# Twelve and twelve modulation-weight chunks beside the first two groups of key products, in place of sixteen and eight

**Profile.** The page is one execution under the profiler, slowest core; times in us unless marked ns, Lnnn a source line. Parts: engine busy times, 40 slices in busy tenths (PEclk is TensorE's granted clock), DMA queues, the critical chain, the costliest instruction groups (busy, mean ns, idle before and its releaser), DMA issues.

```text
span 750.0 us, 11214 instructions; the slowest of 8 cores (741.3 to 750.0 us)
## 1 busy us (share of the span) xinstructions
PE 694.4 (93%) x4377; PEld 501.3 (67%) x4377; DVE 524.3 (70%) x812; ACT 385.2 (51%) x521; POOL 65.9 (9%) x72
## 2 busy tenths in 40 slices
PE   3688999999999999999989999989999899899995
PEld 2166788799888875465655655669999844555663
DVE  4356767774212145999699988877888876889886
ACT  2323323231212145756577776766666656757773
POOL 2071000000000030110210000002222000000000
PEclk9988999999999999999999999999999999999999
DMA  8999899983899499899999999995776899799994
GB/s 260 341 310 321 273 313 329 329 288 98 278 287 268 128 269 325 248 262 280 270 307 306 302 301 309 305 300 153 210 214 211 254 290 247 223 303 340 318 338 140
DMA packets 56838, 203.42 MB, mean 271 GB/s; under 512 B 6824, under 2 KB 7080, under 8 KB 56072
## 3 DMA queue, kind: packets, MB, share of 16 engines
q1 hardware_dynamic: 55056, 195.92, 84.3%
q0 software_dynamic: 1728, 6.78, 3.3%
HBM read 200.90 MB, written 1.77 MB: 270 GB/s over the span
## 4 chain that ended last, share of the span: by engine, by line
PE 44%; DVE 23%; DMA 19%; ACT 7%; issue 4%; SPq 2%; DVEq 0%; POOLq 0%; ACTq 0%; POOL 0%
PE bank L550 43%; DMA raw<-w_own 14%; DVE w_lo L1306 14%; DMA wide_slots<-w_ada 4%; ACT w_hi L1062 4%; DVE tmp L1605 1%; SPq L530 1%; ACT shrs L1062 1%; DVE ax_lo L1716 1%; ACT ax_hi L1062 1%; PE bank L574 1%; DVE mxs L1689 1%; ACT am_hi L1062 1%; DVE e_att L1686 1%; DVE negM L1450 0%
## 5 line engine op out<-in xcount | busy, mean ns | idle before, releaser
L1306 DVE TENSOR_TENSOR w_lo<-raw,w_hi 128x1024 fp32r<-128x1024 f32 (+1 forms) x269 | 314.6, 1197 | 84.7 <-ACT w_hi L1062 83.7
L1062 ACT ACTIVATE w_hi<-raw 128x1024 fp32r<-128x1024 f32 (+1 forms) x269 | 274.6, 1031 | 191.1 <-DMA raw<-w_own 84.2
L550 PE MATMUL bank<-w_hi,own_hi 128*72 128x512 f32 x272 | 114.3, 420 | 8.2 <-DVE w_lo L1306 7.1
L550 PE MATMUL bank<-w_lo,own_hi 128*72 128x512 f32 x272 | 107.8, 396 | 0.0
L550 PE MATMUL bank<-w_hi,own_lo 128*72 128x512 f32 x272 | 107.6, 396 | 0.0
L550 PE MATMUL bank<-h_hi,w_hi 128*128 128x256 f32 x448 | 94.8, 293 | 2.7 <-DVE h_lo L1358 2.7
L550 PE MATMUL bank<-h_lo,w_hi 128*128 128x256 f32 x448 | 91.4, 286 | 0.0
L550 PE MATMUL bank<-h_hi,w_lo 128*128 128x256 f32 x448 | 91.3, 286 | 0.0
L550 PEld LDWEIGHTS bank<-h_hi,w_hi 128*128 128x128 f32 x448 | 70.7, 193 | 22.3 <-issue 18.2
L550 PEld LDWEIGHTS bank<-h_lo,w_hi 128*128 128x128 f32 x448 | 70.9, 192 | 0.0
L550 PEld LDWEIGHTS bank<-h_hi,w_lo 128*128 128x128 f32 x448 | 70.6, 191 | 0.0
(11 more groups left out here) (316 smaller groups left out, 957.5 us busy)
## 6 DMA issues: line engine op xcount, KB each, us to landing
raw<-w_own SPq DMA_DIRECT2D x232, 512.0 KB, 6.6
raw<-w_ada SPq DMA_DIRECT2D x55, 512.0 KB, 9.6
wide_slots<-w_ada SPq DMA_DIRECT2D x41, 512.0 KB, 11.3
raw<-w_kv SPq DMA_DIRECT2D x21, 512.0 KB, 11.0
x_n<-x_t SPq DMA_DIRECT2D x4, 1040.0 KB, 11.6
raw<-x_tok SPq DMA_DIRECT2D x16, 256.0 KB, 5.4
wide_slots<-w_kv SPq DMA_DIRECT2D x7, 512.0 KB, 8.7
mask<-mask POOLq DMA_DIRECT2D x1, 1480.0 KB, 12.4
```

Source lines behind the costliest of these rows:

```text
L550: return nc.tensor.matmul(out, lhsT, rhs, start=start, stop=stop, skip_group_check=True)
L1062: return nc.scalar.activation(out, in_, func, **kw)
L1306: V.tensor_tensor(w_lo[:, m % SPLIT, 0:n], raw_of("w", m)[0][:, 0:n], w_hi[:, m % SPLIT, 0:n], ALU.subtract).then_inc(lo_dve, 1)
```

**Timings so far.**

| | before |
|---|---|
| median of 3 runs | 750.81 us (750.71 to 751.2) |
| profiled execution, its time | 751.83 us |
| its span, slowest core (7) | 750.0 us |
| spans of the eight cores | 748.4, 748.7, 741.3, 748.5, 742.9, 747.5, 749.8, 750.0 us |
| mean granted clock of the cores | 0.982 to 0.989 |
| PE, DVE, ACT busy | 694.4, 524.3, 385.2 us |
| DMA | 203.42 MB, mean 271 GB/s |

**Reference program.**

```python
mod = jax.nn.silu(c) @ w_ada + b_ada            # w_ada: 2048 x 6144
shift, scale, gate = jnp.split(mod[:, None, :], 3, axis=-1)
h = rmsnorm(x, norm_pre) * (1 + scale) + shift
u = h @ w_in
q_a, k_a, v_a, z_a, q_m, k_m, v_m, o_m, z_m, i_m, f_m, g_a, g_m = split_in(u)
```

**Modification.** In group 0 the ada chunks came in four runs of four (after tiles 1, 3, 5 and 7), in group 1 in two runs (tiles 3 and 7). Now both groups have three runs of four: group 0 after tiles 1, 3 and 6, group 1 after tiles 1, 4 and 7. Groups 2 to 5 keep two runs (tiles 3 and 7). The last four chunks of modulation block 2 so move from group 0 to group 1; hence group 1 makes its modulation, its tiles of h and its splits at the later places that group 0 already had (tiles 4 to 7 in place of 1 to 6). The order of the loads follows.

```diff
+RUN = 4
+
+def ada_run(g, t):
+
+    ends = {0: (1, 3, 6), 1: (1, 4, 7)}.get(g, (3, 7) if g + 2 < ADA_SS else ())
+    before = ADA_CH + RUN * (3 * min(g, 2) + 2 * max(g - 2, 0))
+    return range(before + RUN * ends.index(t), before + RUN * ends.index(t) + RUN) if t in ends else ()
+
 for _g in range(GROUPS):
     for _t in range(ADA_CH):
-        if _g == 0:
-            STREAM += [("ada", ADA_CH + 2 * _t), ("ada", ADA_CH + 2 * _t + 1)]
-            if _t == 1:
-                STREAM.append(("w", 1))
-        elif _g + 2 < ADA_SS:
-            STREAM.append(("ada", (_g + 2) * ADA_CH + _t))
-        if _g + 1 < GROUPS and _t in ((1, 5) if _g else (5, 7)):
-            STREAM.append(("w", 2 * _g + 2 + (_t == (5 if _g else 7))))
+        STREAM += [("ada", n) for n in ada_run(_g, _t)]
+        if _g == 0 and _t == 1:
+            STREAM.append(("w", 1))
+        if _g + 1 < GROUPS and _t in ((1, 5) if _g > 1 else (5, 7)):
+            STREAM.append(("w", 2 * _g + 2 + (_t == (5 if _g > 1 else 7))))
@@ tensor
                     key_product(g, t)
-                    for i in range(4):
-                        if g == 0 and t % 2 == 1:
-                            ada_chunk(ADA_CH + 2 * t - 2 + i)
-                        elif g and g + 2 < ADA_SS and t % 4 == 3:
-                            ada_chunk((g + 2) * ADA_CH + t - 3 + i)
-                    if t == (1 if g else 4) and g + 1 < GROUPS:
+                    for n in ada_run(g, t):
+                        ada_chunk(n)
+                    if t == (1 if g > 1 else 4) and g + 1 < GROUPS:
                         mod_columns(g + 1)
@@ vector
-                    if g + 1 < GROUPS and t == (1 if g else 4):
+                    if g + 1 < GROUPS and t == (1 if g > 1 else 4):
                         mod_out(g + 1)
                         group_scale(g + 1)
-                    if g + 1 < GROUPS and t == (2 if g else 5):
+                    if g + 1 < GROUPS and t == (2 if g > 1 else 5):
                         tile_input(2 * g + 2)
-                    if g + 1 < GROUPS and t == (4 if g else 6):
+                    if g + 1 < GROUPS and t == (4 if g > 1 else 6):
                         tile_input(2 * g + 3)
-                    if t == (4 if g else 6):
+                    if t == (4 if g > 1 else 6):
                         split_lo(2 * g + 2)
-                    if g + 1 < GROUPS and t == (6 if g else 7):
+                    if g + 1 < GROUPS and t == (6 if g > 1 else 7):
                         split_lo(2 * g + 3)
```

**Effect.** New time over old: 1.0104, so slower.

| | before | changed |
|---|---|---|
| median, first chip | 751.0 us (4 runs) | 759.97 us (4 runs) |
| changed to before | | 1.0104 (1.0083 to 1.0125) |
| profiled execution, span of its slowest core | 751.83, 750.0 us (core 7) | 760.26, 758.4 us (core 0) |
| DMA, over the span | 271 GB/s | 268 GB/s |
| the same, on another chip (the third, below) | | 1.0055 (1.0014 to 1.0095) |

The change made the kernel slower by 9 us; 748.2 us was forecast. Instructions and bytes are unchanged (11214, 203.42 MB).

A forecast was written before the change was run, and what follows sets the result against it. Group 0's ada products were taken to wait on w_ada transfers, and group 1's start then on VectorE's split. (4.0 - 1.1 - 0.5) x 0.9 = 2.2 us, 2.6 with the clock drop perhaps lost, gave 748.2 us, range 745.0 to 751.3.

The forecast's parts named there:

- 0.5 us of waits on transfers: After 89 us, DMA engines already full: an earlier PE eats the transfers' lead, 0.5 us taken off the gain.
- The transfers can't keep up: Groups 1 to 5: PE waits in several short pieces, each lowering the clock by about 2 us; 753 us; slower 0.12.
- The start of group 1: Group 1 starts near 63.3 us, after VectorE's second weight split, in place of 67.3: 4.0 us gained.
- The sum: Groups 0 and 1: four chunks, about 2 us of PE, move; PE work stays the same; (4.0 - 1.1 - 0.5) x 0.9.
- The new wait before group 2: End of group 1: VectorE has some 7.4 us of work against PE's 6.3 us of products, about 1.1 us of wait.
- The slow clock after TensorE's idle time: Group 1 after PE idles about 2.5 us: slow clock, worth about 2 us, left in both kernels.
- 0.4 us of gain: Slowest core may lose its clock drop, which other cores lacked there: gain 2.6 us in place of 2.2.
- 0.9 of a shift in the key stage: After 160 us no DMA wait up to 270 us, so the shift is kept; 0.9 of it counted in the last stage.

**Why the prediction was wrong.**

**The main cause of the 9 us was not in the forecast: the order of the loads in groups 2 to 5.** The forecast took these groups to run as before but for 0.5 us of waits on transfers. But the change rewrites the list of loads for every group. In groups 2 to 5, whose work on the engines it leaves alone, two loads of modulation weights ("ada") used to go ahead of the first load of key weights ("w"); now the w load comes first and four ada loads stand behind it. The issuing engine waits for the slots in that order, and the w load's slot is freed only when VectorE has split the chunk in it, after tile 4. On core 0 this wait rose from 19.3 to 46.3 us over the four groups, and the issues came in one burst of ten; on core 7 the DMA engines fell from full (320 GB/s) to 0.88 busy (271 GB/s) from 89 to 105 us; the four groups took 72.6 us in place of 65.1 (medians of the cores). The kernel before with nothing changed but that order took 72.6 us for these groups, and on a second chip it was slower than the unaltered one, 1.0055 (1.0013 to 1.0096). The loss lay where the first w load waits for another w chunk's slot, from group 3 on: groups 3 to 5 took 19.5, 17.8 and 17.9 us in that run, in place of 16.5, 16.1 and 16.1, and group 2 its 16.1. On that chip the changed kernel with the old order put back in these groups took 66.7 us for them and 1.0023 (0.9994 to 1.0051) in all, and with each w load moved behind its run of four ada loads 64.9 us and 1.0002 (0.9981 to 1.0023). The changed kernel as it is had 1.0104 on the first chip and 1.0055 (1.0014 to 1.0095) on a third. I had never written out the list of loads for the groups above 1.

**"The transfers can't keep up" was the right symptom with the wrong cause.** The strongest counter-case said that TensorE, being earlier, would use up the lead of the transfers, wait in several short pieces, and lose about 2 us of clock at each, at 753 us in all. TensorE did wait on transfers in groups 2 to 5, in short pieces (2.6 us in four waits on core 0), but the granted clock stayed at 1.00 there on every core, and the DMA engines had room. The loss came as runs of ada products that took longer: on core 0 eight of them took 25.0 us in place of 15.7. With the old order the same TensorE program kept the engines full at 324 to 334 GB/s, and groups 3 to 5 took 16.2, 16.6 and 16.1 us, as in the kernel before. Only group 2 stayed about 1 us longer, at 17.2 us with the engines full; for that the counter-case may hold, and the 0.5 us counted for it was too little. It is not isolated, and with the w loads behind the runs group 2 took 16.1 us, so the order plays a part there too.

**The start of group 1: right.** Forecast from VectorE's second split: 63.3 us in place of 67.3. Measured on the core of the forecast, core 7: 63.50 against 67.34 us. In the median over the cores it was 63.0 against 66.4 us.

**The sum forgot where the four chunks went: wrong.** The forecast said that TensorE's work stays the same in sum, and then carried the whole 4.0 us past group 1. But before, group 1 began with those chunks done; now they run inside it, and a run of four takes 1.85 us (57.89 to 59.74 us on core 7). With the wait of 0.75 us at group 2, 3.84 - 1.85 - 0.75 leaves 1.2 us; core 7's modulation in group 2 came 1.5 us earlier (86.92 against 88.43 us). At that point core 7, from which alone the forecast was read, was the most favourable core. In the median over the cores the modulation was at 86.8 us against 86.6: no gain. One thing that took it is seen on core 1, whose last run of group 1 waits 1.29 and 0.20 us for its chunks. So even with the loads in the old order throughout the change was worth nothing: 0.9998 (0.9976 to 1.0019).

**The new wait before group 2: right in kind, 0.75 us in place of the 1.1 forecast** on core 7, where a late modulation leaves VectorE behind TensorE.

**The slow clock after TensorE's idle time: kept in kind, but shorter.** The forecast left it, at about 2 us, in both kernels, and added 0.4 us of gain in case the slowest core lost it. Core 7 still had it after 2.07 us of idling, but over 60 to 76 us its granted clock was 0.89 in place of 0.79: pairs of key matmuls that take 0.64 us, in place of 0.40 at full clock, are seen from 63.5 to 66.7 us, before from 67.3 to 71.4. By an estimate from these rows, that makes group 1 about 0.4 us shorter, which would cover the 0.3 us that the sum above leaves over. The lower clock now stood on three of the eight cores in that stretch (0.89), before on one. It is not what made the kernel slow: between 86 and 156 us the clock was 1.00 on all cores in both.

The Trainium skill, on the page Perfetto Trace Analysis, section Optimization Strategy, advises to take the gaps of the engine in question and to find the semaphore that ends them. Here that had to be done twice: TensorE's gaps name a transfer, and only the gaps of the queue that issues it name VectorE. The same section says that a gap repeating over a stretch can mean too few buffers; here the repeating gaps went away with the same ten slots, once their order was put back. Its section Per-instruction lifecycle says that a DMA's movement lies outside the slice that the profile shows for it; the trace agrees: an issue takes 0.33 us, and the ada loads of the changed kernel's core 0 land 9.5 us (`raw`) and 14.2 us (`wide_slots`) after their issue, in the median, from 104 to 156 us.

**What stays open.** On the first chip the changed kernel lost 9.0 us, and its modulation of group 6 was 7.6 us late (medians of the cores). On the third chip it lost 0.55% by the ratio, with an interval that reaches 0.95%, so it isn't shown that the two chips differ. The forecast took 0.9 of a shift in the key stage to reach the end of the kernel; how much does was not isolated.

**What to carry to other kernels.**

When loads go through a ring of slots from one in-order queue, write out the list before and after a change, for every stage, and for each load note who frees its slot and when: a load that waits for its slot holds back every load behind it. Here the loads whose slots are freed late did best behind those whose slots are freed earlier. When a transfer is waited for while the DMA share falls below 1, suspect an issue that came late and look at the waits of the issuing queue. And when work is moved from one stage to the next, subtract it from the gain at the next stage's end, and read the gain on all cores, not on the slowest alone.

**What the runs showed of the hardware.**

Ten loads of 512 KB issued within 6 us and followed by 11.7 us without an issue, group after group, left the DMA engines at 0.92 busy and 283 GB/s over 104 to 156 us (core 0), where the same loads issued in pieces, in the kernel before, kept them at 1.00 and 324 GB/s. Ten slots hold one group's loads, by an estimate from that rate about 16 us of transfer (5.24 MB at 324 GB/s), so a gap in the issues of three quarters of that already leaves the engines idle at times. TensorE's busy time hardly shows it: on that core and stretch it still read 49.41 of 52 us, while the matmuls in it fell from 423 to 367.
